# Sliding-window attention: scores of two key blocks merged to 128 keys by a predicated copy, masks applied after the transposes

**Profile.** The page is one execution under the profiler, slowest core; times in us unless marked ns, Lnnn a source line. Parts: engine busy times, 40 slices in busy tenths (PEclk is TensorE's granted clock), DMA queues, the critical chain, the costliest instruction groups (busy, mean ns, idle before and its releaser), DMA issues.

```text
span 1733.7 us, 28365 instructions; the slowest of 8 cores (1718.3 to 1733.7 us)
## 1 busy us (share of the span) xinstructions
PE 1634.7 (94%) x9316; PEld 754.7 (44%) x9316; DVE 839.1 (48%) x1337; ACT 618.7 (36%) x1275; POOL 529.4 (31%) x535
## 2 busy tenths in 40 slices
PE   5899999999969999899999999999999999999996
PEld 2455555444424444344344444444444444443443
DVE  2444432555771346676234566832456772332432
ACT  3311122324662223564233255622335572311211
POOL 1001123224451333655213254512226651202002
PEclk9999999999989999999999999999999999999998
DMA  9799769778656668995854593565769866434532
GB/s 206 157 215 183 135 108 181 190 197 204 182 130 178 167 169 203 209 192 88 238 200 142 160 218 104 150 199 140 198 179 234 172 213 205 146 117 162 183 120 99
DMA packets 111293, 298.00 MB, mean 172 GB/s; under 512 B 13936, under 2 KB 35696, under 8 KB 110960
## 3 DMA queue, kind: packets, MB, share of 16 engines
q1 hardware_dynamic: 91040, 228.84, 42.5%
q0 software_dynamic: 19392, 66.27, 24.9%
q10 hardware_dynamic: 720, 1.09, 0.2%
HBM read 301.32 MB, written 67.37 MB: 213 GB/s over the span
## 4 chain that ended last, share of the span: by engine, by line
PE 81%; DMA 7%; DVE 6%; issue 3%; ACT 2%; POOL 1%; SPq 0%; DVEq 0%; ACTq 0%; POOLq 0%
PE ps L667 54%; PE ps L700 16%; PE ps L799 3%; PE ps L738 3%; DMA wac<-ws 2%; DMA RR<-ush 2%; PE ps L765 1%; DMA S<-xT 1%; PE ps L755 1%; DMA ws<-wall 1%; PE ps L776 1%; DMA ws<-wd 1%; PE ps L685 1%; DVE sm L1073 1%; DVE X L991 1%
## 5 line engine op out<-in xcount | busy, mean ns | idle before, releaser
L667 PE MATMUL ps<-xnF,ws 128*128 128x512 bf16 x2464 | 560.6, 383 | 16.1 <-DVE tm L996 5.5
L667 PE MATMUL ps<-xnM,ws 128*128 128x512 bf16 x1696 | 390.8, 383 | 6.6 <-DVE xnM L985 4.0
L667 PEld LDWEIGHTS ps<-xnF,ws 128*128 128x128 bf16 x2464 | 239.0, 98 | 323.3 <-issue 51.9
L700 PE MATMUL ps<-Hb,ws 128*128 128x512 bf16 x1232 | 270.7, 379 | 4.2 <-DMA ws<-wd 4.2
L996 DVE SCALAR_TENSOR_TENSOR tm<-tm,ps 128x512 f32<-128x512 f32 (+1 forms) x198 | 127.0, 642 | 266.4 <-ACT tm L857 264.4
L667 PEld LDWEIGHTS ps<-xnM,ws 128*128 128x128 bf16 x1696 | 163.7, 98 | 208.2 <-issue 24.9
L857 ACT ACTIVATE tm<-ps 128x512 f32<-128x512 f32 (+1 forms) x198 | 110.1, 559 | 353.4 <-PE ps L667 353.3
L700 PEld LDWEIGHTS ps<-Hb,ws 128*128 128x128 bf16 x1232 | 119.6, 98 | 151.4 <-issue 9.6
L1136 POOL TENSOR_TENSOR acc<-acc,tm 128x512 f32<-128x512 f32 x56 | 72.3, 1291 | 348.5 <-ACT tm L825 344.8
L1183 POOL TENSOR_TENSOR Pr<-S,sm 128x1024 bf16<-128x1024 f32 x64 | 123.1, 1923 | 127.5 <-DVE sm L1060 111.8
L667 PE MATMUL ps<-cq,ws 128*128 128x512 bf16 (+1 forms) x1008 | 150.3, 303 | 2.9 <-DVE cq L985 2.8
(11 more groups left out here) (137 smaller groups left out, 1480.9 us busy)
## 6 DMA issues: line engine op xcount, KB each, us to landing
ws<-wac SPq DMA_DIRECT2D x225, 512.0 KB, 4.5
ws<-wall POOLq DMA_DIRECT2D x77, 512.0 KB, 8.3
wac<-ws SPq DMA_DIRECT2D x70, 512.0 KB, 8.4
ws<-wdc SPq DMA_DIRECT2D x64, 352.0 KB, 3.1
RR<-ush SPq DMA_DIRECT2D x128, 135.0 KB, 6.6
ws<-wd POOLq DMA_DIRECT2D x48, 352.0 KB, 6.7
wdc<-ws SPq DMA_DIRECT2D x32, 352.0 KB, 7.1
outT<-X SPq DMA_DIRECT2D x32, 256.0 KB, 3.5
```

The source lines that it names most:

```text
L667: m = mul(p[:, 0:N], lhsT=w[:, c, sub * 128:sub * 128 + 128], rhs=rhs[:, c, 0:N], start=c == 0, stop=c == 7)
L700: m = mul(p[:, 0:N], lhsT=w[:, j, :], rhs=h[:, fc, 0:N], start=fc == 0, stop=fc == NFC - 1)
```

**Timings so far.**

- median of 3 runs: 1731.77 us (1731.74 to 1737.97)
- profiled execution: 1734.7 us, span of its slowest core 1733.7 us
- mean granted TensorE clock, 8 cores: 0.975 to 0.983
- busy: TensorE: 1634.7 us (94%)
- busy: VectorE: 839.1 us (48%)
- busy: ScalarE: 618.7 us (36%)
- busy: GpSimd: 529.4 us (31%)
- chain that ended last: TensorE 81%, DMA 7%, VectorE 6%, issue 3%, ScalarE 2%, GpSimd 1%

**Computes.**

```python
def sliding_window_gqa_sinks(q, k, v, sinks):          # 16 query heads, 4 kv heads, head size 64
    ...
    scores = jnp.einsum("bnqkgd,bnskd->bnkgqs", qb, kb) * (HEAD_DIM ** -0.5)   # 128 x 256 per block and head
    qi = jnp.arange(WINDOW)[:, None]
    sj = jnp.arange(2 * WINDOW)[None, :] - WINDOW
    rel = qi - sj
    allowed = (rel >= 0) & (rel < WINDOW)
    allowed = allowed[None] & ((blk > 0) | (sj[None] >= 0))      # no keys before position 0
    scores = jnp.where(allowed[None, :, None, None], scores, NEG_INF)
    m = jnp.maximum(jnp.max(scores, axis=-1, keepdims=True), sink)
    p = jnp.exp(scores - m)
    probs = p / (jnp.sum(p, axis=-1, keepdims=True) + jnp.exp(sink - m))
    out = jnp.einsum("bnkgqs,bnskd->bnqkgd", probs, vb)
```

**Change tried.** The scores S hold 128 keys for each head instead of 256. VectorE copies the previous block's scores from PSUM to S (in the first block of the sequence part it adds a mask of -1e30 instead, where there is no previous block), and then a `copy_predicated` puts the own block's scores over them where s <= q. Maximum, exponentials and normalising go over 128 keys and the sink. TensorE transposes four blocks of 128 x 128 a unit instead of eight. VectorE, no longer ScalarE, takes the transposed probabilities from PSUM, in two products with 0/1 masks that give the two halves of PT for the unchanged product with V. The four score blocks lie in one PSUM tensor of two banks, so that one instruction reads them all. The cost of `at` in the scheduler's table changes, and with it the order of the steps.

```diff
-    "conv": (2.2, 0.65, 0.7, 2.6), "at": (1.3, 3.8, 3.8, 2.2), ...
+    "conv": (2.2, 0.65, 0.7, 2.6), "at": (1.1, 2.3, 3.4, 2.2), ...
...
-        S = sb("S", [128, 3, 4, 260], F32)
-        Pr = sb("Pr", [128, 2, 4, 256], BF16)
-        PT = sb("PT", [128, 2, 1024], BF16)
+        S = sb("S", [128, 3, 4, 132], F32)
+        Pr = sb("Pr", [128, 2, 4, 128], BF16)
+        PT = sb("PT", [128, 2, 2, 512], BF16)
...
-        masks = sb("masks_sb", [128, 2, 256], BF16)
+        masks = sb("masks_sb", [128, 4, 128], BF16)
...
+        psB = es.enter_context(nc.psum_tensor("psb", [128, 2, NT], F32))
...
+        joint = psB[:].rearrange("p e (i k) -> p (e i) k", i=2)
...  TensorE
-                        for kt in range(2):
-                            for j in range(4):
-                                c0 = (kt * 4 + j) * 128
-                                m = pe.e.transpose(p[:, c0:c0 + 128], Pr[:, u % 2, j, kt * 128:kt * 128 + 128], ident[:])
+                        for j in range(4):
+                            m = pe.e.transpose(p[:, j * 128:j * 128 + 128], Pr[:, u % 2, j, :], ident[:])
...
-                                        rhs=PT[:, u % 2, kt * 512 + e * 256:kt * 512 + e * 256 + 256], start=kt == 0, stop=kt == 1)
+                                        rhs=PT[:, u % 2, kt, e * 256:e * 256 + 256], start=kt == 0, stop=kt == 1)
...  ScalarE
-                            f_(out=S[:, u % 3, h, 0:257], in_=S[:, u % 3, h, 0:257], func=AF.Exp, scale=0.125, bias=sm[:, u % 4, 1, h:h + 1],
+                            f_(out=S[:, u % 3, h, 0:129], in_=S[:, u % 3, h, 0:129], func=AF.Exp, scale=0.125, bias=sm[:, u % 4, 1, h:h + 1],
                                accum_out=sm[:, u % 4, 2, h:h + 1]).then_inc(ex.h, ex.mark(u, h))
-                    if 3 <= k < UNITS + 3:
-                        u = w - 3
-                        act.wait_ge(mm, mm.of("tr", u))
-                        if u >= 2:
-                            act.wait_ge(mm, mm.of("ov", u - 2))
-                        f_(out=PT[:, u % 2, :], in_=bank("tr", u)[:].bitcast(BF16), func=AF.Copy).then_inc(pt.h, pt.mark(u))
...  VectorE
-                        for e in range(2):
-                            tt(out=S[:, w % 3, 2 * e:2 * e + 2, 0:256], in0=bank("sc", w, e)[:, :].rearrange("p (h k) -> p h k", h=2),
-                               in1=masks[:, var:var + 1, :].to_broadcast([128, 2, 256]), op=ALU.add).then_inc(mk.h, mk.mark(w, e))
-                        dve.wait_ge(mk, mk.of(w, 1))
+                        if t == 0 and bl == 0:
+                            m = tt(out=out, in0=joint[:, :, 0:128], in1=masks[:, 0:1, :].to_broadcast([128, 4, 128]), op=ALU.add)
+                        else:
+                            m = cp(out=out, in_=joint[:, :, 0:128])
+                        m.then_inc(mc.h, mc.mark(w))
+                        dve.wait_ge(mc, mc.of(w))
+                        dve.e.copy_predicated(out=out, mask=masks[:, 1:2, :].bitcast(mybir.dt.int16).to_broadcast([128, 4, 128]),
+                                              data=joint[:, :, 128:256]).then_inc(mk.h, mk.mark(w))
+                        dve.wait_ge(mk, mk.of(w))
                         dve.wait_ge(sk, sk.of(w))
-                        dve.e.tensor_reduce(out=sm[:, w % 4, 0, :], in_=S[:, w % 3, :, 0:257], axis=AX.X, op=ALU.max).then_inc(mx.h, mx.mark(w))
+                        dve.e.tensor_reduce(out=sm[:, w % 4, 0, :], in_=S[:, w % 3, :, 0:129], axis=AX.X, op=ALU.max).then_inc(mx.h, mx.mark(w))
...
+                    if 3 <= k < UNITS + 3:
+                        u = w - 3
+                        dve.wait_ge(mm, mm.of("tr", u))
+                        if u >= 2:
+                            dve.wait_ge(mm, mm.of("ov", u - 2))
+                        y = bank("tr", u)[:].bitcast(BF16)[:, 0:512].rearrange("p (h q) -> p h q", h=4)
+                        for kt in range(2):
+                            tt(out=PT[:, u % 2, kt, :].rearrange("p (h q) -> p h q", h=4), in0=y,
+                               in1=masks[:, 3 - kt:4 - kt, :].to_broadcast([128, 4, 128]), op=ALU.mult).then_inc(pt.h, pt.mark(u, kt))
...  GpSimd
-                        tt(out=Pr[:, u % 2, :, :], in0=S[:, u % 3, :, 0:256], ...to_broadcast([128, 4, 256]),
+                        tt(out=Pr[:, u % 2, :, :], in0=S[:, u % 3, :, 0:128], ...to_broadcast([128, 4, 128]),
                            op=ALU.mult).then_inc(pn.h, pn.mark(u))
```

More of the change, by code:

```diff
@@ L60 @@
     "tab": (0, 3.8, 5.0, 0), "kv": (7.8, 2.8, 2.8, 3.5), "q": (2.0, 0.6, 1.4, 1.3), "qend": (0.3, 0, 1.4, 1.3), "glu": (3.5, 0.6, 0.7, 0),
-    "conv": (2.2, 0.65, 0.7, 2.6), "at": (1.3, 3.8, 3.8, 2.2), "lns": (1.4, 4.5, 0.7, 0), "lnb": (0, 0, 0.7, 0), "lna": (0, 1.5, 1.6, 1.3),
+    "conv": (2.2, 0.65, 0.7, 2.6), "at": (1.1, 2.3, 3.4, 2.2), "lns": (1.4, 4.5, 0.7, 0), "lnb": (0, 0, 0.7, 0), "lna": (0, 1.5, 1.6, 1.3),
     "gin": (3.5, 1.4, 0, 0), "gout": (3.5, 0, 1.4, 1.3), "wo": (1.75, 0.65, 0.7, 1.3),
@@ L407, in build_nc @@
     pos_d = dt("pos", [128, TL], I32, kind="ExternalInput").ap()
-    masks_d = dt("masks", [128, 2, 256], F32, kind="ExternalInput").ap()
+    masks_d = dt("masks", [128, 4, 128], F32, kind="ExternalInput").ap()
     wall_d = dt("wall", [NBLK, 128, 2048], F32, kind="ExternalInput").ap()
@@ L478, in build_nc @@
         Hh = RR[:].rearrange("p a b c -> p (a b c)")[:, 0:NFC * HALO].rearrange("p (a b) -> p a b", a=NFC)
-        ps = [es.enter_context(nc.psum_tensor(f"ps{i}", [128, NT], F32)) for i in range(8)]
+        psA = [es.enter_context(nc.psum_tensor(f"ps{i}", [128, NT], F32)) for i in range(4)]
+        psB = es.enter_context(nc.psum_tensor("psb", [128, 2, NT], F32))
+        psC = [es.enter_context(nc.psum_tensor(f"ps{i}", [128, NT], F32)) for i in (6, 7)]
+        ps = psA + [psB[:, 0, :], psB[:, 1, :]] + psC
+        joint = psB[:].rearrange("p e (i k) -> p (e i) k", i=2)
         def x_of(t):
@@ L553, in build_nc @@
         sk = sem("sk")
-        mk, mx, nx, rc = sem("mk"), sem("mx"), sem("nx"), sem("rc")
+        mc, mk, mx, nx, rc = sem("mc"), sem("mk"), sem("mx"), sem("nx"), sem("rc")
         ex = sem("ex")
@@ L586, in bank_free @@
             if k == "sc":
-                return mk, mk.of(*r)
+                return mk, mk.of(r[0])
             if k == "tr":
-                return pt, pt.of(*r)
+                return pt, pt.of(*r, 1)
             if k == "ov":
@@ L770, in pe_program @@
                         p = begin("ov", u // 2) if ip == 0 else bank("ov", u // 2)
-                        pe.wait_ge(pt, pt.of(u))
+                        pe.wait_ge(pt, pt.of(u, 1))
                         pe.wait_ge(vk, vk.of(t, bl))
@@ L1062, in dve_program @@
                         bl = unit(w)[1]
-                        var = 1 if t == 0 and bl == 0 else 0
+                        out = S[:, w % 3, :, 0:128]
                         dve.wait_ge(k_masks, k_masks.of(0))
@@ L1176, in pool_program @@
                         so = w % 4 * 4
-                        pool.e.tensor_copy(out=S[:, w % 3, :, 256:257], in_=sink8[:, so:so + 4].rearrange("p (h k) -> p h k", k=1)).then_inc(sk.h, sk.mark(w))
+                        pool.e.tensor_copy(out=S[:, w % 3, :, 128:129], in_=sink8[:, so:so + 4].rearrange("p (h k) -> p h k", k=1)).then_inc(sk.h, sk.mark(w))
                     if 2 <= k < UNITS + 2:
@@ L1182, in pool_program @@
                             pool.wait_ge(mm, mm.of("tr", u - 2))
-                        tt(out=Pr[:, u % 2, :, :], in0=S[:, u % 3, :, 0:256], in1=sm[:, u % 4, 3, :].rearrange("p (h k) -> p h k", k=1).to_broadcast([128, 4, 256]),
+                        tt(out=Pr[:, u % 2, :, :], in0=S[:, u % 3, :, 0:128], in1=sm[:, u % 4, 3, :].rearrange("p (h k) -> p h k", k=1).to_broadcast([128, 4, 128]),
                            op=ALU.mult).then_inc(pn.h, pn.mark(u))
@@ L1364, in _masks @@
     s = np.arange(128)[None, :]
[L1365 to L1368, removed]
+    cur = (s <= q).astype(np.float32)
+    prev = (s > q).astype(np.float32)
+    none = np.full((128, 128), NEG if first else 0.0, np.float32)
+    m = np.stack([none, cur, cur.T, prev.T], axis=1)
     return np.ascontiguousarray(m)
```

**Forecast.** The prediction took the kernel to be bound by TensorE, busy 94% of the span. Its sum was 1731.8 - 20.3 (removed transposes) + 4 (new waits) = about 1715 us, range 1699 to 1732.

**Effect.** The edit saved 0.54% of the run time.

The changed kernel takes 0.9946 of the time of the kernel before (95% interval 0.9925 to 0.9967); against 1731.77 us that is 9.4 us less. A second comparison gave 0.9951 (0.9934 to 0.9968). The profiled execution took 1725.3 us, with spans of 1708.5 to 1724.2 us on the eight cores.

A forecast was written before the change was run, and what follows sets the result against it.

The forecast's parts named there:

- The price of the transposes: TensorE, attention units: 512 transposes cover 40.6 us, so the 256 removed cover 20.3 us.
- That the removed transposes lie nearly all on the path: TensorE, units woven between projections: what a unit costs TensorE is paid in the span, so nearly all 20.3 us.
- The new waits, 3 to 5 us: VectorE's in-order queue in the attention windows: 5 us more work fits, but some bank releases come later, 3 to 5 us.
- VectorE's added work: VectorE in each attention unit: 3.4 us of work against 2.6, so 0.8 us more a unit.
- ScalarE and GpSimd: Attention units: ScalarE about 1.8 us less a unit; GpSimd's product from 1.9 us to about 1.1.
- the shorter chain may give back a few: TensorE's waits before transposes: of 21 us idle there, the shorter chain may return a few us.
- The new order of steps, 5 us either way: Scheduler: the changed cost weaves the steps in another order, allowed 5 us either way.
- The other side: Four tails: VectorE sets the pace, 50 us more VectorE work, half exposed, time 1741 us; slower was given 0.12.

**Why the prediction was right in its direction and wrong in its size.**

The forecast was 16.8 us faster, 1715 against 1731.8 us; measured were 9.4 us faster (0.9946, interval 0.9925 to 0.9967). The main cause of the outcome: what TensorE no longer does while attention units are woven in came back as waits. From the first to the last scores of a tile, summed over the four tiles, TensorE was busy 9.8 us less and idle 8.5 us more, and 7.1 us of new waits are for VectorE's read of one PSUM bank (6.5 to 13.6 us a core). The time that was won, 9.0 us of 196.0, was won in the tails, from a tile's last scores to its last product with V, and 7.3 us of the 8.8 that a second pair of profiles shows there stay when the removed transposes are put back.

By experiment the 9.4 us split so: with all eight transposes put back into the changed kernel it ran at 0.998 of the kernel before, 3.5 us faster. So the halved transposes are worth 5.9 us, where the sum had 20.3, and the rest of the change wins 3.5 us, where the sum had 4 us lost.

- **The price of the transposes, a step that failed.** The sum divided the 40.6 us that 512 transposes cover and took half, 20.3 us. The records of four in place of eight still cover 25.9 us, so 256 transposes were 14.7 us, 57 ns each. The records of a row overlap: each lasts 223 ns in the mean, and the next one starts 56 ns after it in most cases. So the eight records of a unit cover one whole record and seven short steps, 0.63 us, and four of them cover 0.40 us: the whole record stays when the row gets shorter. The Trainium skill has both parts in "TensorE: Matmul & The Clock Gate": under "Single matmul latency", a matmul alone costs a fixed part beside its columns; under "Step-by-step: what each phase is for", that part is hidden in a stream, where one after another costs about its columns. The trace agrees: 57 ns for 128 columns at the clock's upper level of 2.4 GHz (128/2.4 is 53 ns).
- **That the removed transposes lie nearly all on the path, the step that failed by more.** With four transposes alone in the kernel before, the time fell by 5.2 us (0.997, 0.9955 to 0.9986); with eight put back into the changed kernel it was 0.998 of the kernel before, 5 to 6 us more than the changed one. So 14.7 us of work are worth 5 to 6 us of time. TensorE 94% busy did not mean that TensorE alone set the pace: it fills four PSUM banks in turn, VectorE empties them in its queue's order, and a shorter TensorE step comes to the bank earlier than VectorE does. In the third of the four tiles, where the clock is full and no transfer is waited for, TensorE took 6.62 us a unit before and VectorE 6.77 (core 4, mean of four units), so VectorE was already the slower of the two by 0.15 us; after, they took 6.39 and 7.13. Removing 2.5 us of transposes there saved 1.3 us with VectorE as it was and 2.5 us with the two mask products taken off VectorE. In the whole kernel VectorE is not all of it: with four transposes alone its bank accounts for 3.3 us of the 10.5 us of new idle time, and waits for the convolution's input from DRAM for 4.2.
- **The new waits, 3 to 5 us, too small, and for one half of the reason.** TensorE's idle time rose by 4.7 us a core (97.0 to 101.8), which looks like the forecast but is so by luck: it is 8.5 us more from first to last scores and 3.3 us less in the tails, which the sum had left out, and in the second pair of profiles it is 6.4 us. The waits for VectorE's read of the gate bank (the PSUM bank of a feed-forward layer's gate projection, which TensorE may fill again only after that read) alone rose by 7.1 us a core. The prediction put new waits down to VectorE's added work alone; in the third tile the shorter TensorE step gave 1.3 us of the new idle and VectorE's longer run 1.8, together the 3.1 that the change has there. With the two products with 0/1 masks taken off VectorE again, the gate-bank waits fell to 5.1 us a core; without the predicated copy, to 5.9.
- **VectorE's added work was overrated.** Expected were 0.8 us a unit; its busy time rose by 9.5 us, 0.15 us a unit. Its unbroken run of a unit, with the short waits between dependent steps, rose by 0.36 us (3.56 to 3.92), and it is the run that TensorE meets. The two products were priced at 0.68 each, as other reads of 512 elements from PSUM, all in f32; with bf16 from PSUM they take 417 ns. The Trainium skill gives a reason in "VectorE: DVE Perf Modes", under "Why PSUM operands drop a tier": with PSUM operands two bf16 elements a cycle are still possible, for fp32 one. The trace agrees, 417 ns against 671. The predicated copy took 735 ns and the copy 662, near the estimate of 680. Even so VectorE's work counts: with the two products gone the kernel took 0.9904 instead of 0.9946, 7.3 us less, since they stand in the queue ahead of the bank's read.
- **ScalarE and GpSimd, put aside too early.** The prediction counted about 1.8 us less for ScalarE and 0.8 for GpSimd in each unit (measured 1.4 and 0.87; the exponential of 129 elements took 392 ns, not 300), saw that "the shorter chain may give back a few" us, and left them out of the sum. The tails were won by the part of the change that is not the transposes, and there TensorE waits for the chain of a unit, GpSimd's product last. How much ScalarE, GpSimd and VectorE each won of it was not separated.
- **The new order of steps, 5 us either way,** was no question: 5 of 695 places differ.
- **The other side** (1741 us, VectorE setting the pace in the tails) did not come: the tails got shorter. But VectorE did set the pace at times, between the first and the last scores.

TensorE of core 7 in the tail of the last tile shows how that tail, 3.6 of the 9.0 us in the mean of the cores, was won. Before:

```profile
1411.44 1.02 PE L685 MATMUL ps<-acc,onesf_sb 128*128 128x512 f32 x2
1414.79 0.61 PE L765 MATMUL ps<-ident_sb,Pr 128*128 128x128 bf16 x8 [2.33 <-POOL Pr L1183]
1415.33 0.41 PE L776 MATMUL ps<-PT,V 128*64 128x256 bf16 x4
1415.67 8.73 PE L667 MATMUL ps<-xnM,ws 128*128 128x512 bf16 x32
```

After:

```profile
1400.77 1.02 PE L689 MATMUL ps<-acc,onesf_sb 128*128 128x512 f32 x2
1402.68 0.38 PE L767 MATMUL ps<-ident_sb,Pr 128*128 128x128 bf16 x4 [0.89 <-POOL Pr L1193]
1402.99 0.41 PE L778 MATMUL ps<-PT,V 128*64 128x256 bf16 x4
1403.33 7.08 PE L671 MATMUL ps<-xnM,ws 128*128 128x512 bf16 x32
```

GpSimd's product that makes the probabilities Pr, now 1.05 us instead of 1.92, is waited for 0.89 us instead of 2.33. On every core this wait is 2.3 us before, 2.3 with four transposes alone, 0.9 after and 0.5 in the changed kernel with eight, so the transposes are not what shortened it. The 32 matmuls behind it take 7.08 us instead of 8.73, since the granted clock no longer falls to the lower of its two levels after the pause. Before, it does so on seven of the eight cores, after on none. Over that tail of core 7 it is 0.95 before and 1.00 after, as the windows of the two kernels (before, after) say in the third column from the end.

```profile
1391.45:1424.74 33.29, 30.91 (x167) 14.09 (x168) 26.96 (x40) 25.05 (x46) 15.66 (x11) 0.95 0.63 218
```

```profile
1381.27:1410.75 29.48, 28.36 (x151) 12.80 (x152) 26.76 (x47) 20.70 (x42) 12.78 (x11) 1.00 0.73 269
```

What stays open: why 14.7 us are worth no more than 5.9 us even where VectorE has little to do. With the transposed probabilities PT copied by ScalarE and no mask products, the kernel with eight transposes took 0.9938 and the one with four 0.9904, though the third tile shows the removed work in full. In the first two tiles TensorE waits for the convolution's input from DRAM and its clock falls at times (mean 0.98 and 0.97 there with four transposes); these waits shrank a little with eight, but they also vary from run to run, and no run isolates them. In the executions that its ratio compares, the granted clock was 0.9776 with four transposes alone and 0.9787 for the kernel before: fewer transposes may cost a little clock, which was not isolated either.

**What to carry to other kernels.**

Price one of a row of short matmuls by what the row loses when it gets shorter, not by the row's busy time over its number. Where TensorE shares a few PSUM banks with an in-order engine, a high busy share does not make each microsecond saved on TensorE a microsecond of time: look at how long that engine's unbroken run is ahead of the read that frees the next bank. Work on the critical engine's neighbours is best moved out of that run: here PT made by one ScalarE copy instead of VectorE's two products, with the masks left out, was worth 7 us, as much as the halved transposes or more. What the masks would cost on another engine no run shows.

**What the runs showed of the hardware.**

- A pause of TensorE was paid for twice. After 2.33 us of waiting the next 32 matmuls took 8.73 us, with the granted clock at 0.5 for part of them; after 0.89 us they took 7.08, with the clock at 1.00.
- A predicated copy of 128x512 f32 from PSUM, with a 16-bit mask repeated over four heads, took 735 ns, 73 ns more than the plain copy of the same shape (662 ns).
- Half the elements are not half the time: ScalarE's exponential took 392 ns for 129 elements and 499 for 257, VectorE's maximum 691 ns for 516 and 1224 for 1028.
